# A Griffin-style block: another order of its middle and end, and gate products as pairs of 64-row matmuls

## The diff under test

It does two things. First, the order: xr is computed a tile ahead of k from the fifth turn on (XR), where one turn takes two xr tiles; the last turn has none; the values' quarters are spread over two turns; a gate chunk of the merge comes in the last turn. Slabs get their buffers by a table (SLOT), and five late slabs go to buffers of the RG-LRU, once its last tile is done. Branch R comes whole before most of branch A. Second, the gates: the weights of r and i of a 64-channel block lie side by side (in the second block in the order i, r), and one matmul takes 64 rows of weights and of input and gives r and i of one block for 512 tokens. The sigmoids go by quarters.

```diff
-FILL1 = {1: ("ga", 1), 3: ("q", 1), 5: ("ma", 1)}
-FILL2 = {0: ("ga", 0), 1: ("gr", 1), 2: ("v", 1), 3: ("ma", 0), 4: ("v", 2), 5: ("mr", 0), 6: ("v", 3), 7: ("mr", 1)}
+FILL1 = {1: ("ma", 0), 2: ("ga", 1), 6: ("mr", 0)}
+FILL2 = {0: ("ga", 0), 1: ("gr", 1), 3: ("q", 1), 5: ("ma", 1)}
+VALUES = {2: 1, 4: 2, 6: 3}
+XR = {1: 1, 2: 2, 3: 3, 4: 4, 5: 6, 6: 7}
...
-    jobs += [("wr", k, 1) for k in range(KT - 1)] + [("wa", k, 1) for k in range(KT - 1)]
-    jobs += [("wr", KT - 1, 1), ("wa", KT - 1, 1)]
+    jobs += [("mr", 1, 4), ("k", CT - 1, 1)]
+    jobs += [(name, k, 1) for name in ("wr", "wa") for k in range(KT)]
...
+LATE = [FIRST["k", CT - 1]] + [FIRST["wr", kt] for kt in range(4)]
...
+        late_raw = [xpad[:, 0:D], xc[:, :], xc_hi_f[:, :], xc_lo_f[:, :], i_t[:, :]]
...
                 def load(n):
-                    if n >= RING_LO:
-                        sy.wait_ge(s_used, n - RING_LO + 1)
...
+                    at, previous = SLOT[n]
+                    if n in LATE:
+                        sy.wait_ge(s_ur, CT)
+                    elif previous is not None:
+                        sy.wait_ge(s_used, previous + 1)
...
-                def gate_r_sigmoid(i):
-                    act.wait_ge(s_gp, 2 * i + 1)
-                    nc.scalar.activation(r_t, ps_s[:, :], ACT.Sigmoid, bias=par("ba", i)).then_inc(s_r, 1)
-
-                def gate_i_sigmoid(i):
-                    act.wait_ge(s_gp, 2 * i + 2)
-                    nc.scalar.activation(i_t[:, :], ps_s[:, :], ACT.Sigmoid, bias=par("bx", i)).then_inc(s_i, 1)
+                def gate_sigmoids(i, g):
+                    act.wait_ge(s_gp, 2 * i + g + 1)
+                    cols = slice(g * BANK, (g + 1) * BANK)
+                    for rows, of in ((ROWS_0, ps_s[ROWS_0, 0:BANK]), (ROWS_1, ps_s[ROWS_1, BANK:2 * BANK])):
+                        nc.scalar.activation(r_t[rows, cols], of, ACT.Sigmoid, bias=par("ba", i, rows)).then_inc(s_r, 1)
+                    for rows, at, of in ((ROWS_0, ROWS_1, ps_s[ROWS_1, 0:BANK]), (ROWS_1, ROWS_0, ps_s[ROWS_0, BANK:2 * BANK])):
+                        nc.scalar.activation(i_t[rows, cols], of, ACT.Sigmoid, bias=par("bx", i, at)).then_inc(s_i, 1)
...
-                        pe.wait_ge(s_r, i + 1)
-                    for b in range(2):
-                        cols = slice(b * BANK, (b + 1) * BANK)
-                        for p, (w, z) in enumerate(((gw_hi, xc_hi), (gw_hi, xc_lo), (gw_lo, xc_hi))):
-                            last = mm(ps_s[:, cols], w[:, g, :], z[:, cols], start=(p == 0), stop=(p == 2))
+                        pe.wait_ge(s_r, 4 * i + 2)
+                        pe.wait_ge(s_i, 4 * i + 2)
+                    cols = slice(g * BANK, (g + 1) * BANK)
+                    for p, (w, z) in enumerate(((gw_hi, xc_hi), (gw_hi, xc_lo), (gw_lo, xc_hi))):
+                        for b, rows in enumerate((ROWS_0, ROWS_1)):
+                            last = mm(ps_s[:, b * BANK:(b + 1) * BANK], w[rows, :], z[rows, cols], start=(p == 0), stop=(p == 2))
...
+                    elif i == 4:
+                        gates(4, 1)
+                        pe.wait_ge(s_osum, 2 * i)
+                        tile_part("xr", 5, ps_a, 0, KT)
+                        values(q, 0)
+                        values(q, 1)
+                        gates(5, 0)
...
                 i = CT - 1
                 a, b = 2 * i - 2, 2 * i - 1
-                f2 = FILL2[i]
-                pe.wait_ge(s_osum, 2 * i - 2)
-                tile_part("xr", i, ps_a, 0, KT)
+                values(3, 2)
                 scores(a)
+                values(3, 3)
+                bank_free(("mr", 0))
+                chunk(("mr", 1), 0, KT // 2)
...
-                branch("wa", 4, KT - 1, ps_b, ua_hi, gate_a)
-                branch("wr", KT - 1, KT, ps_a, ur_hi, gate_r)
-                branch("wa", KT - 1, KT, ps_b, ua_hi, gate_a)
+                branch("wa", 5, KT, ps_b, ua_hi, gate_a)
```

More of the change, by code:

```diff
@@ L83 @@
 N_GATE = {c: n + 1 for n, c in enumerate([c for c in CHUNKS if c[0] in ("ga", "gr")])}
-W_OUT_AFTER = [FIRST[job] for job in (("wr", 5), ("wa", 0), ("wr", 7), ("wa", 7))]
+W_OUT_AFTER = [FIRST["wa", kt] for kt in (2, 3, 4, 6)]
 SLAB_AFTER = [0, 1, 1]
@@ L90, with slots @@
 POOL_LO_START = [3, 4]
-POOL_LO = POOL_LO_START + [FIRST[job] for job in (("wr", 3), ("wr", 5), ("wa", 1), ("wa", 3), ("wa", 5), ("wr", KT - 1))]
-W_OUT_HI = [0, 2, 1, 3]
-W_OUT_EARLY = 2
+POOL_LO = POOL_LO_START + [FIRST[job] for job in (("wr", 3), ("wr", 6), ("wa", 1), ("wa", 4))]
+W_OUT_HI = [0, 1, 2, 3]
 RING_LO, RING_HI = 6, 5
+LATE = [FIRST["k", CT - 1]] + [FIRST["wr", kt] for kt in range(4)]
+def slots():
+    slot, held, freed = {}, {}, []
+    for n in range(RING):
+        if n < RING_LO:
+            slot[n] = n, None
+        elif n in LATE:
+            slot[n] = RING_LO + LATE.index(n), None
+        else:
+            first = min(held, key=held.get)
+            slot[n] = first, held.pop(first)
+        held[slot[n][0]] = n
+    return slot
+SLOT = slots()
+NTH = {n: sum(SLOT[m][0] == SLOT[n][0] for m in range(n + 1)) for n in SLOT}
 V0_TILES, V0_COLS = 3, 2 * P + HEADS
@@ L380, in _, with mask_rows, gated_input @@
-                for m in POOL_LO[len(POOL_LO_START):]:
+                def mask_rows(i):
+                    pool.wait_ge(s_s, 2 * i)
+                    for h in range(2):
+                        r0 = HD * (1 - h)
+                        pool.dma_start(k_lo[r0:r0 + 3, h, :].bitcast(f32), c_d[:, 2 * i + h, :]).then_inc(s_crow, 16)
+                def gated_input(j):
+                    pool.wait_ge(s_i, 4 * j + 4)
+                    nc.gpsimd.tensor_tensor(i_t[:, :], i_t[:, :], xc[:, :], ALU.mult).then_inc(s_ix, 1)
+                    pool.wait_ge(s_ix, 2 * j + 1)
+                    nc.gpsimd.tensor_tensor(i_t[:, :], i_t[:, :], valid_b[:, :], ALU.mult).then_inc(s_ix, 1)
@@ new lines, in _ @@
+                gate_weights(0)
+                pool.wait_ge(s_fact, 3)
+                pool.wait_ge(s_fdve, 2)
+                nc.gpsimd.tensor_tensor(f_1, f_1, f_0, ALU.subtract).then_inc(s_logf, 1)
+                pool.wait_ge(s_logf, 1)
+                nc.gpsimd.tensor_tensor(f_1, f_1, valid_b[0:HEADS, :], ALU.mult).then_inc(s_logf, 1)
+                pool.wait_ge(s_chi, 1)
+                pool.dma_start(c_d[0], f_hi.bitcast(f32)).then_inc(s_c_out, 16)
+                keys_other_half(0)
@@ new lines, in _ @@
+                pool.wait_ge(s_clo, 1)
+                pool.dma_start(c_d[1], f_lo.bitcast(f32)).then_inc(s_c_out, 16)
+                gated_input(0)
+                for i in range(1, CT - 1):
+                    if i < 5:
+                        gate_weights(i)
+                    else:
+                        if i == 5:
+                            gated_input(5)
+                        gate_weights(i + 1)
+                    mask_rows(i)
+                    if i == 4:
+                        gate_weights(5)
+                    keys_other_half(i)
+                    gated_input(XR[i])
@@ L381, in _ @@
+                mask_rows(CT - 1)
+                slab_lo(POOL_LO[len(POOL_LO_START)])
+                keys_other_half(CT - 1)
+                for m in POOL_LO[len(POOL_LO_START) + 1:]:
                     slab_lo(m)
@@ L606, in _ @@
                 for i in range(1, CT - 1):
[L607 to L613, removed]
+                    a, b, j = 2 * i - 2, 2 * i - 1, XR[i]
+                    f1, f2, q = FILL1.get(i), FILL2.get(i), VALUES.get(i)
+                    if i - 1 in VALUES:
+                        v = VALUES[i - 1]
+                        values_hi(v, 2)
+                        if i == 5:
+                            gates_rest(5)
+                        else:
+                            exp_row(a)
+                        values_hi(v, 3)
+                        hi_until(LAST["v", v] + 4)
+                        if i == 5:
+                            exp_row(a)
+                        hi_until(LAST["v", v] + 5)
+                    else:
+                        hi_until(FIRST["xr", j])
+                        if i > 1:
+                            gates_rest(XR[i - 1])
+                        exp_row(a)
+                        hi_until(FIRST["xr", j] + 1)
+                    if i == 4:
+                        split_q(1)
                     probs_hi(a)
                     exp_row(b)
-                    conv_first(i)
+                    conv_first(j)
                     pv_half(a)
                     probs_hi(b)
-                    hi_until(FIRST["xr", i] + RING_HI - 1)
-                    conv_hi(i)
+                    hi_until(FIRST["xr", j] + RING_HI - 1)
+                    conv_hi(j)
                     queries_one(i)
-                    after(("xr", i))
+                    if i == 4:
+                        gate_sigmoids(4, 0)
+                    after(("xr", j))
                     keys_hi(i)
@@ L625, in _ @@
                     after(("k", i))
```

(190 more changed lines are left out.)

350 lines of the change are left out of this document (139 added, 211 removed).

## What the kernel has to compute

```python
h = rms_norm(x, pre_norm_w)
q, k, v, f_logit, gate_a, x_r, gate_r, mg_a, mg_r = split_columns(h @ w_in + b_in)
y_a = forgetting_attention(q, k, v, log_sigmoid(f_logit))        # 16 heads of 64, causal
y_a = (y_a * silu(gate_a)) @ w_branch_a
xc = causal_depthwise_conv(x_r, conv_w, conv_b)                  # 4 taps
xb = xc.reshape(bsz, seq, 16, 64)
r = sigmoid(einsum('bsgi,gij->bsgj', xb, rg_wa) + rg_ba)         # a 64 x 64 product per block
i = sigmoid(einsum('bsgi,gij->bsgj', xb, rg_wx) + rg_bx)
log_a = -8 * r * softplus(-lam); a = exp(log_a)
h_t = a_t * h_{t-1} + sqrt(1 - a_t**2) * (i_t * x_t)             # over the tokens
y_r = (h * silu(gate_r)) @ w_branch_r
m = sigmoid(mg_a) * y_a + sigmoid(mg_r) * y_r
x = x + rms_norm(m @ w_out, post_norm_w)
```

## Where the time went without the edit

| | before |
|---|---|
| median of 3 runs | 521.01 us |
| profiled execution: time, span of its slowest core | 514.36 us, 512.4 us |
| TensorE busy | 463.0 us (90%), 2,460 matmuls |
| VectorE busy | 353.8 us (69%) |
| ScalarE busy | 304.9 us (59%) |
| GpSimd busy | 94.6 us (18%) |
| granted clock of that core | 0.968 |

### One profiled run, no edit

How to read it: one execution, slowest core, us unless ns; L and a number is a source line. 1 busy time by engine, 2 the same in 40 slices (tenths; PEclk the granted TensorE clock), 3 DMA queues, 4 the chain that set the end, 5 groups by cost and what they waited for, 6 DMA issues and landing times. The chain is left out here.

```text
span 512.4 us, 6356 instructions; the slowest of 8 cores (503.5 to 512.4 us)
## 1 busy us (share of the span) xinstructions
PE 463.0 (90%) x2460; PEld 390.1 (76%) x2460; DVE 353.8 (69%) x432; ACT 304.9 (59%) x379; POOL 94.6 (18%) x89
## 2 busy tenths in 40 slices
PE   4899997799989999998999999979999999588565
PEld 2789885678768899886789998857899988466454
DVE  4667677859938954296599444873993567899782
ACT  4475456946894865175848532857486238876621
POOL 2004040410023004000310220004003101636000
PEclk9999999899999999999899999998999999999679
DMA  8902529631761112108412121192120213987201
GB/s 204 334 10 53 186 75 278 178 97 44 183 228 49 43 41 70 62 6 248 158 48 57 28 89 43 44 293 79 44 80 4 89 41 88 311 282 298 90 0 42
DMA packets 17468, 58.87 MB, mean 115 GB/s; under 512 B 2749, under 2 KB 2749, under 8 KB 17438
## 3 DMA queue, kind: packets, MB, share of 16 engines
q1 hardware_dynamic: 14482, 51.98, 31.9%
q0 software_dynamic: 2800, 6.40, 5.1%
q10 hardware_dynamic: 156, 0.08, 0.1%
HBM read 53.87 MB, written 0.72 MB: 107 GB/s over the span
## 5 line engine op out<-in xcount | busy, mean ns | idle before, releaser
L745 DVE TENSOR_TENSOR w_lo<-w_lo_f,w_hi 128x1024 fp32r<-128x1024 f32 (+2 forms) x73 | 93.0, 1294 | 24.7 <-ACT w_hi L394 24.4
L394 ACT ACTIVATE w_hi<-w_lo_f 128x1024 fp32r<-128x1024 f32 (+2 forms) x81 | 82.3, 1046 | 21.5 <-DMA w_lo_f<-in_slabs 20.9
L1216 PE MATMUL ps_x<-w_lo,h_hi 128*128 128x256 f32 x192 | 54.3, 283 | 0.0
L1217 PE MATMUL ps_x<-w_hi,h_lo 128*128 128x256 f32 x192 | 54.3, 283 | 0.0
L1215 PE MATMUL ps_x<-w_hi,h_hi 128*128 128x256 f32 x192 | 54.3, 283 | 0.0
L1152 PE MATMUL ps_a<-h_hi,w_hi 128*128 128x512 f32 x128 | 40.7, 400 | 3.3 <-DVE w_lo L745 3.3
L930 DVE TENSOR_REDUCE mx<-ps_s 128x1 f32<-128x1024 f32 x16 | 19.5, 1220 | 34.7 <-PE ps_s L1244 34.6
L558 ACT ACTIVATE probs<-ps_s,ngm 128x1024 f32<-128x1024 f32 x16 | 17.9, 1116 | 39.9 <-DVE ngm L932 39.8
L1152 PE MATMUL ps_b<-h_hi,w_hi 128*128 128x512 f32 x128 | 40.7, 399 | 0.0
L1152 PE MATMUL ps_a<-h_lo,w_hi 128*128 128x512 f32 x128 | 39.6, 390 | 0.0
L1152 PE MATMUL ps_b<-h_lo,w_hi 128*128 128x512 f32 x128 | 39.6, 390 | 0.0
(11 more groups left out here) (257 smaller groups left out, 1098.8 us busy)
## 6 DMA issues: line engine op xcount, KB each, us to landing
w_lo_f<-in_slabs SPq DMA_DIRECT2D x78, 512.0 KB, 6.0
k_hi<-k_hi POOLq DMA_DIRECT2D x16, 256.0 KB, 6.4
h_lo_f<-in_slabs SPq DMA_DIRECT2D x4, 1024.0 KB, 8.5
xc<-in_x SPq DMA_DIRECT2D x2, 512.0 KB, 6.2
p_t_f<-in_x SPq DMA_DIRECT2D x2, 512.0 KB, 15.1
merge<-in_b_merge POOLq DMA_DIRECT2D x2, 512.0 KB, 9.3
w_lo_f<-in_slabs SPq DMA_DIRECT2D x2, 408.0 KB, 8.7
xpad<-in_x SPq DMA_DIRECT2D x1, 512.0 KB, 5.9
```

The source lines that it names most:

```text
L394: nc.scalar.activation(w_hi[:, m % RING_HI, 0:width(m)], w_lo_f[:, m % RING_LO, 0:width(m)], ACT.Copy).then_inc(s_whi, 1)
L745: nc.vector.tensor_tensor(w_lo[:, m % RING_LO, 0:width(m)], w_lo_f[:, m % RING_LO, 0:width(m)], w_hi[:, m % RING_HI, 0:width(m)].bitcast(f ...
L1216: mm(dst, h_hi[:, kt, tok], wlo[:, cols], start=False, stop=False)
L1217: last = mm(dst, h_lo[:, kt, tok], whi[:, cols], start=False, stop=(kt == KT - 1))
```

## Timing with the edit

Slower: a run takes 4.6% more time than it did.

The changed kernel took 546.61 us (median of 4 runs, 539.76 to 561.39) where the kernel before took 520.0: ratio 1.046, 95% interval 1.027 to 1.065. Timed once more beside a kernel before it gave 1.047 (1.041 to 1.053). It is 4.6% slower, and the forecast was 507 us. Some executions fall in a slower state of the chip (550.17 and 561.39 us here), and every ratio in this document compares the others alone (here 539.76 and 543.04 us of the changed kernel), so a ratio can differ a little from that of the medians beside it.

What follows compares the result with a forecast made beforehand. The prediction took TensorE to bound the body and a VectorE chain the end; 10 (idle) + 2 (clock) + 7 (gates) - 5 (new waits) = 14 us gave 507 us, between 496 and 517 us.

Steps and rivals of the forecast that it cites:

- The end: From 430 us on: 10 of 17.5 us of TensorE's idle time come back, and 2 us from a fuller clock.
- The gate products: Gate matmuls in TensorE's queue: overlapping 64-row neighbours save 11 us if fully overlapped, 7 us counted with changes between shapes.
- I count 5 us of new waits: Middle: two projections in one turn with convolution and recurrence on VectorE, eight sigmoids a tile on ScalarE; 5 us lost.
- The rival named in the prediction: Gate products: neighbours don't overlap (7 us lost), extra-close tiles' gates wait 15 us more for VectorE; 529 us; slower chance 0.05.

## Afterwards

### Why the prediction was wrong

The forecast was 507 us, 14 us faster; the kernel became about 25 us slower (ratio 1.047, interval 1.041 to 1.053). The main cause is that the middle of the kernel, from the first tile projection behind the start to the first branch product, got 34 us of new waits and with them a lower clock; before, TensorE had filled it to all but 8 us. Both parts of the change bring such waits, each by itself: the new order alone took 529.9 us with 22 us of them, and the new gate products alone 524.5 us with 14, against 514.8 us. The waits of the gate part come from sigmoids cut into half-filled pieces, and the time that the order lost from three places in the queues of the engines; both are shown below.

- **The end** was to give back 10 us of idle time and 2 us of clock. From the last product ahead of the branches to the end of the kernel it took 73.3 us before and 63.0 after, 10.3 us less: 7.8 us of TensorE's idle time and 2.5 us of its busy time, at a clock of 0.90 in place of 0.87. The wait of 6.5 us for a slab, while VectorE was in the last tile's recurrence, is gone. This step held, near enough.
- **The gate products** were to save 7 us of TensorE's queue. A group of six took 0.89 us of the queue in place of 1.37, which is 7.7 us over 16 groups: pairs of 64-row matmuls do run side by side. As a saving of queue it held; as a saving of time it did not. With the sigmoids cut back to two a group (r and i values partly landing in each other's rows), the old order took 515.2 us against 515.6, nothing gained: TensorE's idle time in the middle rose from 9.8 to 18.1 us. Waits for weight slabs are 3.6 us of that, one score product 2.6, the sigmoids 1.3. TensorE was busy for 97% of the stretch, and still was not the only engine that bound it. Why the whole saving came back as waits is read from this one trace; no run tests it.
- **"I count 5 us of new waits"** is the step that failed. It was 34 us of waits, and some 14 us more because matmuls behind them ran at a lower clock (0.94 granted over the middle, 0.98 before). The 5 us had nothing measured under them: the two projections in one turn and the eight sigmoids a tile were named, but what stands ahead of what in the queues of ScalarE and VectorE was not worked out.
- **What the sigmoids cost.** ScalarE took 0.68 us for a sigmoid of 64 rows and 512 tokens, and 0.69 us for one of 128 rows. So four pieces are 2.8 us between the first group of gate matmuls and the second, where one sigmoid of 128 rows and 1,024 tokens had been 1.12 us; and ScalarE's next slab waits as long, and the projection that wants it. The gate part alone lost 1.9%; with two sigmoids a group that loss was gone. The Trainium skill, "ScalarE: Activation LUTs", What ACT_TABLE_LOAD costs, puts an ACTIVATE on 128 rows with a pointer bias at about 280 ns and 0.833 ns per column, which makes an estimated 0.71 us for 512 columns and 1.13 us for 1,024. The trace agrees (0.69 and 1.12 us), and shows the same for 64 rows (0.68 us).
- **What the order cost.** With the old gate products the order lost 2.8%. Three places were mended: a silu put before the slabs that it had stood behind (VectorE's product waited for it, and finished slabs waited behind that product), a gate product moved from the middle of a key projection to near its end, and the probabilities normalised before a recurrence in place of behind it. That took the time from 529.9 to 515.9 us, ratio 1.001. That the three together cost these 14 us is shown; how the 14 us divide among them is not. The silu by itself, moved in the changed kernel, took the wait of 8.5 us to 3.4, and its gain in time is within the noise.
- **The rival named in the prediction** had neighbours that do not overlap, and gate products that wait 15 us more for VectorE where two projections lie close together, at 529 us. They do overlap, and the gate products waited for VectorE for 6.8 us in all in the turn with two projections, whose waits together were about 11 us. The rest lay in turns that the prediction did not look at. The side was right and the mechanism only in part.

Still open: what the mended order lacks. Its middle is 352 us against 337, with about 19 us of waits in pieces of 3.1 us or less, the largest for slabs, for the convolution and for the last sigmoid before the scores. Whether the new loads and buffers of the slabs have a part in them was not tried apart from the order.

### What to carry to other kernels

- When an engine is 97% busy through hand-written queues, a new order is not priced by moving boxes: for every wait of the full engine, follow what stands ahead of its releaser in that engine's queue. Here a 0.29 us product on VectorE that waited for ScalarE held up the slabs behind it, and TensorE for 8.5 us.
- A cut that lets TensorE do two halves at once may leave the engine that reads the result with half-filled instructions, as ScalarE here; count its pieces by columns, and put the price where the next product must wait for them.
- Run each part of a two-part change alone before tuning either; here both lost, for different reasons, and the losses multiplied.

### What the runs showed of the hardware

- Pairs of 64-row matmuls on opposite halves of the rows and in different banks started 0.24 us apart, as one 128-row matmul does (0.23 us). With the switches on either side, six took 0.89 us and not 0.69.
- A sigmoid's time on ScalarE went by its columns and not by its rows: 64 x 512 took 0.68 us, 128 x 512 took 0.69 us, and 128 x 1,024 took 1.12 us.
- Waits cost twice. After the 6.2 us wait for the convolution's low part, with one of 2.3 us shortly ahead of it, the clock was at its lower level for some microseconds; in the trace of the changed kernel:

```profile
294.90 0.79 PE L1368 MATMUL ps_s<-xc_hi,gw_hi 64*128 64x512 f32 x2 [6.18 <-DVE xc_lo L965]
295.46 0.66 PE L1368 MATMUL ps_s<-xc_lo,gw_hi 64*128 64x512 f32 x2
295.88 0.66 PE L1368 MATMUL ps_s<-xc_hi,gw_lo 64*128 64x512 f32 x2
```

Pairs start 0.42 us apart there, against 0.24 at the upper level (2.4 GHz), which is near what 1.2 GHz makes of it. The half key projection that follows took 7.5 us where such a half takes 5.7. A shorter wait can do it: in the kernel before, TensorE had worked at 1.00 up to a wait of 2.75 us for a slab, and worked at 0.50 for the 5 us behind it. A wait of 1.47 us for a sigmoid, with none in the 6 us on either side, did not: the clock stayed at 1.00 both times it came in the changed kernel. In the kernel with the new gate products alone two waits in a row, of 3.2 and 1.4 us, were followed by a half projection of 8.2 us. These are the stretches, with the granted clock third from the end: behind the 6.2 us wait and behind the first of the two waits of 1.47 us in the changed kernel, and behind the 2.75 us wait in the kernel before.

```profile
294.90:299.20 4.30, 4.30 (x13) 3.00 (x14) 0.00 (x0) 3.01 (x5) 0.57 (x1) 0.50 0.08 19
262.40:266.00 3.60, 3.58 (x18) 2.77 (x19) 3.17 (x3) 3.46 (x5) 0.00 (x0) 1.00 0.81 319
344.10:349.00 4.90, 4.89 (x12) 3.87 (x13) 3.58 (x6) 3.21 (x5) 0.00 (x0) 0.50 0.75 281
```
